# Making a weight tile's remainder behind half of a tile's groups

**Trace summary.** The page is one execution under the profiler, slowest core; times in us unless marked ns, Lnnn a source line. Parts: engine busy times, 40 slices in busy tenths (PEclk is TensorE's granted clock), DMA queues, the critical chain, the costliest instruction groups (busy, mean ns, idle before and its releaser), DMA issues.

```text
span 3282.3 us, 40541 instructions
## 1 busy us (share of the span) xinstructions
PE 3229.4 (98%) x16642; PEld 2309.5 (70%) x16642; DVE 1705.4 (52%) x2638; ACT 1152.7 (35%) x1796; POOL 79.0 (2%) x78
## 2 busy tenths in 40 slices
PE   8999999999999999999999999999999999999998
PEld 6778886444447778886444448777888888878887
DVE  4775742212146775743212137447666675686665
ACT  5653322000025653323000025455333355353323
POOL 0000000000000000000000000111000010010000
PEclk9999999999999999999999999999999999999999
DMA  6122268999983112268999992321323222222231
GB/s 200 48 64 81 80 249 354 427 427 427 427 354 118 60 57 73 81 247 324 418 427 427 427 395 84 116 78 60 106 92 103 90 90 65 78 90 98 95 103 64
DMA packets 277078, 623.96 MB, mean 190 GB/s; under 512 B 11217, under 2 KB 208625, under 8 KB 228001
## 3 DMA queue, kind: packets, MB, share of 16 engines
q1 hardware_dynamic: 276368, 621.06, 50.0%
q10 hardware_dynamic: 528, 0.32, 0.0%
HBM read 612.93 MB, written 8.42 MB: 189 GB/s over the span
## 4 chain that ended last, share of the span: by engine, by line
PE 88%; DVE 7%; ACT 2%; DMA 2%; issue 1%; POOL 0%; POOLq 0%; DVEq 0%; SPq 0%; ACTq 0%
PE bank L2631 19%; PE bank L531 17%; PE bank L533 17%; PE bank L532 17%; PE bank L2616 4%; DMA expert_w<-in_w_exp_down 2%; DVE w_lo L208 1%; PE bank L1665 1%; PE bank L2671 1%; PE bank L1629 1%; DVE raw_lo L716 1%; PE bank L2672 1%; ACT w_hi L200 1%; PE bank L3054 1%; DVE h_plain L775 1%
## 5 line engine op out<-in xcount | busy, mean ns | idle before, releaser
L531 PE MATMUL bank<-h_hi,w_hi 128*128 128x512 f32 x1688 | 668.7, 396 | 3.2 <-DVE w_lo L208 2.5
L533 PE MATMUL bank<-h_hi,w_lo 128*128 128x512 f32 x1688 | 658.0, 390 | 0.0
L532 PE MATMUL bank<-h_lo,w_hi 128*128 128x512 f32 x1688 | 657.2, 389 | 0.0
L208 DVE TENSOR_TENSOR w_lo<-w_raw,w_hi 128x2048 fp32r<-128x2048 f32 (+3 forms) x209 | 424.0, 2029 | 141.6 <-ACT w_hi L200 140.8
L2631 PE MATMUL bank<-expert_w,gathered 128*64 128x512 f32 x2016 | 443.2, 594 | 4.3 <-DMA expert_w<-in_w_exp_up 4.2
L200 ACT ACTIVATE w_hi<-w_raw 128x2048 fp32r<-128x2048 f32 (+3 forms) x209 | 355.7, 1702 | 237.7 <-PE bank L533 200.9
L531 PEld LDWEIGHTS bank<-h_hi,w_hi 128*128 128x128 f32 x1688 | 317.0, 188 | 83.6 <-issue 14.4
L533 PEld LDWEIGHTS bank<-h_hi,w_lo 128*128 128x128 f32 x1688 | 316.8, 188 | 67.6
L532 PEld LDWEIGHTS bank<-h_lo,w_hi 128*128 128x128 f32 x1688 | 317.2, 188 | 65.1 <-issue 1.9
L2631 PEld LDWEIGHTS bank<-expert_w,gathered 128*64 128x64 f32 x2016 | 141.6, 137 | 283.9 <-issue 269.0
L2631 PE MATMUL bank<-expert_w,hidden_t 128*64 128x512 f32 x1024 | 224.1, 594 | 5.2 <-DMA expert_w<-in_w_exp_down 5.2
(11 more groups left out here) (472 smaller groups left out, 4707.1 us busy)
## 6 DMA issues: line engine op xcount, KB each, us to landing
expert_w<-in_w_exp_up SPq DMA_DIRECT2D x64, 2048.0 KB, 23.0
expert_w<-in_w_exp_gate SPq DMA_DIRECT2D x62, 2048.0 KB, 23.9
expert_w<-in_w_exp_down SPq DMA_DIRECT2D x62, 2048.0 KB, 25.0
w_raw<-in_ffn_w_up SPq DMA_DIRECT2D x44, 1024.0 KB, 4.9
w_raw<-in_w_branch_gate SPq DMA_DIRECT2D x64, 512.0 KB, 3.7
w_raw<-in_ffn_w_down SPq DMA_DIRECT2D x22, 1024.0 KB, 4.9
w_raw<-in_w_in SPq DMA_DIRECT2D x20, 1024.0 KB, 5.1
w_raw<-in_hgrn_w_in SPq DMA_DIRECT2D x16, 1024.0 KB, 5.2
```

The costliest lines, as they stand in the source:

```text
L208: dve.tensor_tensor(self.w_lo[n % 2][:, 0:e], self.raw[n % self.RAW][:, 0:e], self.w_hi[n % 2][:, 0:e].bitcast(F32), ALU.subtract).then_in ...
L531: pe.matmul(out, st[0], mv[0], start=(j == 0), stop=False)
L532: pe.matmul(out, st[0], mv[1], start=False, stop=False)
L533: last = pe.matmul(out, st[1], mv[0], start=False, stop=(j == len(g.steps) - 1))
```

**Timings so far.**

- median of three runs: 3288.73 us (3282.0 to 3289.29)
- profiled execution: 3284.29 us, span 3282.3 us
- TensorE matmul busy: 3229.4 us, 98% of the span
- VectorE busy: 1705.4 us, 52%
- ScalarE busy: 1152.7 us, 35%
- VectorE remainders, L208: 209 of them, 424.0 us busy, 141.6 us idle in front, 140.8 of these until the high part

**Computes.**

```python
h = rms_norm(x, g_mix[i])
(...) = jnp.split(h @ w_in[i], offsets, axis=-1)
o_a = gqa_block_attention(q, k, ...)
o_b = bidir_ssd(...)
o_c = diff_block_attention(...)
o_d = spatial_gating(d_uv, ...)
gates = jax.nn.sigmoid(h @ w_branch_gate[i]).reshape(b, s, N_BRANCHES, D_MODEL)
merged = jnp.sum(gates * jnp.einsum('bsnc,ncd->bsnd', branches, w_branch[i]), axis=2)
x = x + merged @ w_out[i]
...
x = x + fox_mixer(rmsnorm(x, att_norm_g[j]), att_w_in[j], att_b_f[j], att_w_out[j])
...
x = x + hgrn2_mixer(rmsnorm(x, hgrn_norm_g[j]), hgrn_w_in[j], lower_bounds[layer], hgrn_onorm_g[j], hgrn_w_out[j])
```

**Change tried.** In a stage with side work, from its fourth tile on, in tiles of two or four groups that all have the same number of steps, VectorE makes the next tile's remainder behind the first group (of two) or the second (of four), after that group's own VectorE work and side work. Tiles with unequal groups (gate and branch product) and with eight groups keep their order.

```diff
-                late = t.late_rest or n == count - 1 and len(t.groups) > 4
+                last_late = n == count - 1 and len(t.groups) > 4
+                even = side and n > 2 and len(t.groups) in (2, 4) and len({len(g.steps) for g in t.groups}) == 1
+                late = t.late_rest or last_late or even
+                rest_behind = len(t.groups) // 2 - 1 if even and not t.late_rest else 1
                 if (n + 1 < count or following) and not late:
                     ring.rest(dve, n0 + n + 1)
...
                         lead.dve_during(dve, i)
-                    if late and (n + 1 < count or following) and i == 1:
+                    if late and (n + 1 < count or following) and i == rest_behind:
                         ring.rest(dve, n0 + n + 1)
```

**Estimate beforehand.** TensorE was taken to set the pace where the change acts. 4 us for each mixer stage, 8 in all, less some 2 us of waits ending sooner, made 6 us slower: 3295 us predicted, range 3284 to 3306.

**Outcome.** Run time stayed within half a per cent, up by 0.2%.

The changed kernel takes 3293.26 us (median; 3288.24 to 3296.99), the kernel before, beside it, 3286.51 us (3280.45 to 3289.29). The ratio is 1.002, with a 95% interval of 1.0012 to 1.0027: 4 to 9 us slower, 0.2%.

The account below looks back on a forecast made before the run.

Parts of the forecast that it names:

- TensorE sets the pace: Stages with side work: TensorE busy 1450.57 of 1464.00 us, so moving VectorE's work can win back at most some 13 us.
- the remainder behind the rope: Mixer stages: remainder lands near 171.1, while TensorE now begins the tile at 170.21; about 1 us lost.
- the one behind the softmax: First attention's softmax, mixer stages: remainder would land at 102.0, scores before the next tile end at 101.27; 0.7 us lost.
- each mixer costs 4 us: Both mixer stages: late remainders and two similar places estimated at 4 us for each stage, 8 in all.
- a normalisation: Mixer stages: the subtraction now delays a normalisation by about 1 us.
- a place behind a convolution: Mixer stages: one more place looking like the late remainders, behind a convolution; no size of its own given.
- 2 us of waits would end sooner: Waits that end sooner, place not named: some 2 us taken off the 8 us for the mixer stages.
- late remainders in the attention and the recurrence: Attention's and recurrence's tiles held up about half a microsecond each, giving some 3305 us; slower had chance 0.33.

**Why the prediction was right, and where its terms were not.**

The main cause of the outcome: seven of the 47 remainders that VectorE is to make later, three in each mixer and one in the attention, come too late for TensorE or push back a softmax that TensorE needs. With these seven put back in front and the other forty left behind, the kernel took 3287.88 us beside 3287.65 of the kernel before (ratio 0.9998, 0.9989 to 1.0007). With the seven moved alone it took 3292.45 us (1.0017, 1.0008 to 1.0025), against 1.002 for the whole change. Of the seven, the time itself shows the six of the mixers; the attention's one is shown by the trace alone.

**That TensorE sets the pace, so that earlier side work wins next to nothing: right.** VectorE's idle time in front of the remainders fell from 141.6 to 86.2 us. With the other forty alone it still fell to 90.8 us, and the time was that of before within the interval. TensorE was idle for only 13 us of the 1464 in these stages before, so there was little that an earlier VectorE could give it.

**That in each mixer the remainder behind the rope (the rotation of queries and keys) costs about 1 us, and the one behind the softmax 0.7: right.** The rows of before gave the end of the work that the remainder would follow, its own length (2.29 us) and the start of the tile that needs it. The waits measured 1.00 and 0.72 us in the first mixer, 1.00 and 0.71 in the second.

**That each mixer costs 4 us: too much.** Beside those two places the sum had a normalisation and a place behind a convolution. New idle time is 2.24 us in the first mixer and 2.27 in the second. The normalisation of the softmax that the subtraction now delays was put at about 1 us and made TensorE wait 0.56, where it had waited 0.04 in the first mixer and not at all in the second. The place behind a convolution, which was to give the rest, gave none: there, in the first mixer of the changed kernel, the remainder runs from 186.97 to 188.46 us, and TensorE begins the tile at 188.51 with no idle time. With the six places of the two mixers alone the kernel took 1.0017 (1.0009 to 1.0026) of the time before, which holds the 4.5 us that the trace shows for both.

**That 2 us of waits would end sooner: not so.** Of TensorE's idle times that the change could shorten, matched one by one, only one of 0.24 us went away, and the longer wait behind it took it in.

**What was missed: the attention's fourth tile.** That tile opens with VectorE work of its own, the sums of the forget gate and four gains, which before stood behind the next tile's remainder and now stand in front of it, with 2.86 us in which VectorE waits for ScalarE's part of the forget gate. The remainder starts at 2060.76, as the gains end, and TensorE waits 1.79 us, 1.55 more than the idle time of before. It isn't the half of the groups that makes it late, but the work in front of the groups, which was not looked at. The prediction had named late remainders in the attention and the recurrence as the way to a plainly slower time, with half a microsecond a tile; but apart from this one no tile there waits longer than before. With this remainder moved alone the time was 1.0003 (0.9994 to 1.0012), too close to tell its cost; the trace alone shows it.

So the mechanism was right, but that the sum came so close is luck. The sum of 6 us (8 for the two mixers less 2) met the 6.1 us of new idle time and the 6.75 us by which the median rose, because a mixer term that was 3.5 us too large for the two, a gain of 2 us that didn't come and a cost of 1.55 us that was missing cancel.

The Trainium skill, in "Trainium Architecture — The Big Picture", section "Inside one NeuronCore", says that the engines have instruction streams of their own and synchronize only through semaphores. The trace agrees: VectorE's idle time fell by 55 us with no effect on TensorE, except at the places where what TensorE waited for came from VectorE.

**What to carry to other kernels.**

Work that prepares the next tile has a deadline, and side work of the same engine can have slack (here forty of 47 such moves cost nothing that could be measured): before putting the one behind the other, add for each tile the end of the work in front and the preparation's length, and hold it against the start of the tile that needs it. One rule for all tiles ("behind half of the groups") costs time at the tiles with the longest work in front, here seven of 47, so look for these and for work that opens a tile, and leave them out. Idle time of an engine that waits for the bottleneck is no gain by itself: here 51 us of it went away and the time stayed.

**What the runs showed of the hardware.**

GpSimd's mask addition in the attention took 0.735 to 0.746 us in all 32 cases before the change. After it eight of the 32, those that start while VectorE subtracts, take 2.71 to 2.72 us, and the other 24 stay at 0.73 to 0.75. From the timeline after (start, length, engine, line, operation; idle time before it; POOL is GpSimd):

```profile
2072.88 2.29 DVE L208 TENSOR_TENSOR w_lo<-w_raw,w_hi 128x2048 fp32r<-128x2048 f32 x1
...
2073.04 2.72 POOL L3067 TENSOR_TENSOR minus_c<-minus_c,causal_mask 128x256 f32<-128x256 f32 x1 [6.95 <-DVE nmax L3078]
...
2079.30 0.74 POOL L3067 TENSOR_TENSOR minus_c<-minus_c,causal_mask 128x256 f32<-128x256 f32 x1 [3.54 <-DVE nmax L3078]
```

The first addition starts 0.16 us into the subtraction and ends 0.59 us behind it, so most of its time passes while the subtraction runs; the subtraction keeps its 2.29 us. In the kernel that moves the attention's one remainder alone, an addition starts 1.77 us into a subtraction, and it too ends 0.60 us behind it. A VectorE addition with one input from PSUM (`x<-x,bank`) doesn't do this: the GpSimd additions that overlap it keep their 0.74 us. GpSimd's busy time rose from 79.0 to 104.6 us. It cost no time that shows: with the seven put back in front it is 104.6 us as well, and the kernel takes the time of before. The Trainium skill, in "SBUF — State Buffer", section "Who interferes with whom", says that a VectorE instruction with two SBUF inputs contends with a GpSimd instruction that reads SBUF. The trace agrees with it, 0.74 against 2.72 us.

The stretches in which TensorE's granted clock is at the lower of its two levels differ between profiles: behind the same wait of TensorE, 1.79 and 1.80 us long, the granted clock stayed at 1.00 in two kernels (the seven moved alone, the attention's one alone) and fell to a mean of 0.66 over 5 us in a third (the whole change), where TensorE lost 1.7 us. So two profiles can differ by that much behind the same wait. Whether the other forty remainders had a part in it isn't shown.
